# Spreading the scan's decay sums with one 32-row product per stage in place of four full-precision products

## The chip, the cores and the metric

The kernel runs on one core of one Trainium2 chip. The metric is the device time of one execution in microseconds (us): the median of several runs. A profiled execution of the same program gives the trace that is read below.

## What is computed

A three-layer network of width 1024 over 256 tokens, all in fp32: one block (a feed-forward, a mixer of forgetting attention and a gated delta rule, cross attention to a memory, a feed-forward) and then two layers of a second kind. The change lies in the mixer of these two layers, in the Mamba-2 scan, 32 heads of 64 channels in 4 groups, chunks of 128 tokens:

```python
def ssd_chunked(xdt, a, bm, cm):      # a = A*dt, (b, s, h)
    ...
    a_cum = jnp.cumsum(A, axis=2)     # within a chunk of 128 tokens
    diff = a_cum[:, :, :, None] - a_cum[:, :, None, :]
    decay = jnp.exp(jnp.where(causal, diff, -jnp.inf)).astype(dt_)
    cb = jnp.einsum("bclgn,bcsgn->bclsg", Cc, Bc)
    y_diag = jnp.einsum("bclsg,bclsgr,bcsgrp->bclgrp", cb, decay, X)
    decay_to_end = jnp.exp(a_cum[:, :, -1:] - a_cum).astype(dt_)
    ...
    y_off = jnp.einsum("bclgn,bcgrpn,bclgr->bclgrp", Cc, prev, jnp.exp(a_cum).astype(dt_))
    return (y_diag + y_off).reshape(b, s, h, p)
```

The matrix of decays needs, for every head, the running sum of `a` along the free axis, repeated on all 128 partitions; the running sum along the partitions is the other term of the difference.

## The kernel before

**Matrix products.** Weights stream from memory in chunks of 512 KB (`w_raw`, 4 buffers). ScalarE casts a chunk to `w_hi` (a rounded type, fp32r), VectorE forms the rest `w_lo`, and the activations stand split in the same way; each 128x128 block of weights is then three fp32r products of 256 columns (hi*hi, hi*lo, lo*hi) into the PSUM tile `acc`. A chunk is 24 such products, two "tiles" of 12. There are 4 buffers of `w_hi`/`w_lo`, and a chunk is split three chunks ahead of its use (step `split`, lines 2097 on ScalarE and 1429 on VectorE). Products of two plain fp32 operands are also used, for small things; each of them stands in the trace as two instructions.

**Order.** `order()` writes one plan, a list of steps, by running generators: the linear layers yield after every tile, and side work (`weave`, `spread`) is put between the tiles. Each engine then runs its own part of every step, in the order of the plan; engines meet only by counting semaphores. So a wait in one step holds everything that is behind it on that engine.

**The second mixer** (`hybrid_mixer_2`). The layer `first{L}` has ten blocks of four chunks (`FIRST_BLOCKS`); the six `xbc` blocks each start a convolution (line 1517 on VectorE, 16 products and sums in groups of four; 2155 and 2161 on ScalarE). After nine tiles the step `m2_dt` computes `dt` and `a`. The generator `ssd` is the scan: its first steps are taken at the tiles in `SCAN_AHEAD` (44 is `ss_cum`, 46 `ss_b`, the rest `ss_x`), and the others are woven into `gate_m`, `sc_b`, `gate_a` and `sc_out`.

**The scan.** 16 stages for each layer, one for each (group, chunk of tokens, half of the group), so four heads each. A pair of stages is laid over six tiles: decay of the one; a tile; mask, and the output of the stage before; a tile; decay of the other; a tile; mask and output; three tiles. In a stage:

- TensorE, `ss_decay` (line 1360; in the trace line 1015, `small<-consts_sb,m_a`): for each of the four heads, the column of `a` repeated 128 times is the stationary operand and the triangle `tri` the moving one, both fp32; all 128 output rows then hold the running sum of that head.
- ScalarE, `ss_decay` (2391, 2394, and 2399 where the stage is of the second chunk of tokens): four `Relu` of (sum along partitions minus that sum), one `Exp` over 512 columns, two `Exp` of the sums.
- VectorE, `ss_mask` (1994): times the masked `cb`.
- TensorE, `ss_out` (`small<-m_decay,m_xdt`, with `m_bc,m_state` in the second chunk), then VectorE, `ss_out` (2004 to 2011).

The running sums along the partitions come from `ss_cum` (PE `small<-m_a,consts_sb`, VectorE 1961, ScalarE 2370). The banks `small` are four PSUM buffers in a ring, `tmp` two SBUF buffers in a ring. Stages are numbered n0 to n15 below.

Of the kernel before, what the change touches and what calls it, by code (L numbers as in the profile page):

```python
# [7 lines left out]
F32R = mybir.dt.float32r  # L8
# [3 lines left out]
ADD, SUB, MUL, MAX, MIN = ALU.add, ALU.subtract, ALU.mult, ALU.max, ALU.min  # L12

P = 128
# [160 lines left out]
def pause(steps):  # L175
    for _ in range(steps):
        yield
# [63 lines left out]
def blk(bank, h):  # L241
    return bank[:, P * h:P * h + P]
# [6 lines left out]
class Kernel:  # L249
# [28 lines left out]
    def sb(self, name, shape, dtype=F32, stack=None):  # L278
        return (stack or self.ctx).enter_context(self.nc.sbuf_tensor(name, shape, dtype))
# [419 lines left out]

    def ssd(self, s):  # L700
        self.with_bank("ss_cum", s)
        yield
        self.with_bank("ss_b", s)
        yield
        for g in range(SSM_G):
            for i in range(2):
                self.with_bank("ss_x", s, g, i)
                yield
        stages = [(g, i, half) for g in range(SSM_G) for i in range(2) for half in range(2)]
        s.stages = stages  # L710
        self.step("ss_xe", s, 0)
        yield
        self.with_bank("ss_cb", s, 0, 0)
        yield from pause(3)
        late = None

        def output(st):
            yb = self.small.take()
            self.step("ss_out", s, st, yb)
            s.m.give(st.m)  # L720
            if st.ep:
                s.e_pair.give(st.ep)
            self.small.give(yb)

        for n, (g, i, half) in enumerate(stages):
            st = Scope()
            st.n, st.g, st.i, st.half, st.h0 = n, g, i, half, 8 * g + 4 * half
            bank = self.small.take()
            st.m = s.m.take()
            st.ep = s.e_pair.take() if i else None  # L730
            self.step("ss_decay", s, st, bank)
            self.small.give(bank)
            if i == 0 and half == 1:
                self.with_bank("ss_state", s, g)
            yield
            self.step("ss_mask", s, st)
            if late:
                output(late)
            late = st
            if half == 1 and n + 1 < len(stages):  # L740
                self.with_bank("ss_cb", s, *stages[n + 1][0:2])
            if half == 1 and i == 1 and g + 1 < SSM_G:
                self.step("ss_xe", s, g + 1)
            if half == 1:
                yield from pause(2)
            yield
        output(late)
        yield

    def hybrid_mixer_2(self, L, then):  # L750
        with ExitStack() as outer:
            osb = lambda n, s: self.sb(f"m2{L}_" + n, s, F32, outer)
            s = Scope()
# [5 lines left out]
            sb = lambda n, s_, d=F32: self.sb(f"m2{L}_" + n, s_, d, inner)  # L759
            s.cin = sb("conv_in", [P, 4, T + 3])  # L760
            s.dt, s.a, s.cum = (sb(n, [P, 2, SSM_H]) for n in ("dt", "a", "cum"))
            s.dt_tmp, s.to_end, s.e_a = sb("dt_tmp", [P, 2, SSM_H]), sb("to_end", [P, SSM_H]), sb("e_a", [P, SSM_H])
            s.b_rows, s.xdt = sb("b_rows", [P, 4, P]), sb("xdt", [P, 2, 2048])
            s.xe = sb("xe", [P, 512])
            s.state = [sb(f"state{i}", [P, 512])[:, :] for i in range(2)]
            s.cb = [sb(f"cb{i}", [P, P])[:, :] for i in range(2)]
# [242 lines left out]
def tensor_program(e, k, dry):  # L1009
    pe, dve, act = k.pe, k.dve, k.act  # L1010
    t = Lane(e, pe, dry)
    ident, ones, tri = k.const("ident"), k.const("ones"), k.const("tri")

    def mm(out, lhs, rhs, start):
        return e.matmul(out, lhs, rhs, start=start, stop=True, skip_group_check=True)  # L1015

    def wide(column):

        return column.to_broadcast([P, P])
# [307 lines left out]
    def ss_cum(s, bank):  # L1327
# [3 lines left out]
        mm(bank.buf[:, 32:64], tri, s.a[:, 1, :], True)  # L1331
        mm(bank.buf[:, 64:96], k.const("later"), s.a[:, 0, :], True).then_inc(pe.inc("ss_cum", s.L), 1)

    def ss_b(s, bank):
        t.wait_ge(act, "conv_silu", f"m2{s.L}4")
        t.wait_free(bank, dve, act)
        for g in range(SSM_G):
            done = e.transpose(blk(bank.buf, g), s.bc[:, g, 0:P], ident)
        done.then_inc(pe.inc("ss_b", s.L), 1)
# [14 lines left out]
            pe.inc("ss_cb", s.L, g, i), 1)  # L1354

    def ss_decay(s, st, bank):
        t.wait_ge(dve, "m2_a", s.L)
        t.wait_free(bank, dve, act)
        for n in range(4):
            done = mm(blk(bank.buf, n), wide(s.a[:, st.i, st.h0 + n:st.h0 + n + 1]), tri, True)  # L1360
        done.then_inc(pe.inc("ss_decay", s.L, st.n), 1)

    def ss_state(s, g, bank):
        t.wait_ge(dve, "ss_xe", s.L, g)
# [23 lines left out]
    def reuse(L):  # L1388
# [3 lines left out]
        consts_wait, operand_read, tile, fence, rms_cols, rms_rows, m1_gates, mem_load, gp_cum, gp_v, gp_norm,  # L1392
        gp_scale, gp_k, gp_decay, gp_attn, gp_beta_rows, gp_L, gi_x, gi_y, gi_update, gi_u, gi_w, gs_v, gs_o,
        gs_state, gs_norm, fox_cum, fox_scores, fox_turn, fox_values, ma_scores, ma_turn, ma_values, m2_dt,
        ss_cum, ss_b, ss_x, ss_cb, ss_decay, ss_state, ss_out, reuse)}
    for name, args in k.plan:
        if name in steps:
            steps[name](*args)
# [5 lines left out]
def vector_program(e, k, dry):  # L1404
    pe, dve, act = k.pe, k.dve, k.act
    v = Lane(e, dve, dry)
    ident = k.const("ident")
# [113 lines left out]
    def softplus_in(x, scratch):  # L1521

        e.tensor_scalar(scratch, x, -1.0, None, MUL).then_inc(dve.inc(), 1)
        v.wait_ge(dve)
        e.tensor_tensor(scratch, scratch, x, MIN).then_inc(dve.inc(), 1)
# [308 lines left out]
    def m2_start(s):  # L1834
        v.wait_ge(pe, "fence", s.fence)
        v.wait_ge(act, "fence", s.fence)
        v.wait_ge(dve, "fence", s.fence)
        e.memset(s.cin[:, :, 0:3], 0.0).then_inc(dve.inc(), 1)
        e.memset(s.cx[:, :, 0:2], 0.0).then_inc(dve.inc("m2_pad", s.L), 1)

    def m2_conv_in(s, b, acc, i, cin_free, r):
        v.wait_ge(pe, "chunk", i)
        v.wait_ge(*cin_free)
        v.wait_ge(act, "rms_rows_ready", r.n)
        e.tensor_tensor(s.cin[:, :, 3:3 + T], four(acc.buf), k.rows(r, 4), MUL).then_inc(  # L1845
            dve.inc("m2_conv_in", s.L, b), 1)
        dve.mark("acc", acc.n)
# [18 lines left out]
    def m2_dt(s, needs, r, bank):  # L1866
        b3 = bank.buf[:, 0:64].rearrange("p (i m) -> p i m", i=2)
        v.wait_ge(pe, "m2_dt", s.L)
        v.wait_ge(dve, "rms_inverse", r.n)
        for i in range(2):  # L1870
            e.scalar_tensor_tensor(out=s.dt[:, i, :], in0=b3[:, i, :], scalar=r.cols.buf[:, i:i + 1],
                                   in1=k.param(f"m_dt_bias_2{s.L}", 0, 32), op0=MUL, op1=ADD).then_inc(
                dve.inc("small", bank.n), 1)
        v.wait_ge(dve)
        softplus_in(s.dt[:, :, :], s.dt_tmp[:, :, :])
        dve.mark("m2_softplus_in", s.L)
        v.wait_ge(act, "m2_softplus", s.L)
        e.scalar_tensor_tensor(out=s.dt[:, :, :], in0=s.dt[:, :, :], scalar=0.0, in1=s.dt_tmp[:, :, :], op0=MAX,
                               op1=ADD).then_inc(dve.inc("m2_dt", s.L), 1)
        v.wait_ge(dve)  # L1880
        v.wait_ge(act, "m2_e_a", s.L)
        e.scalar_tensor_tensor(out=s.a[:, :, :], in0=s.dt[:, :, :], scalar=-1.0,
                               in1=s.e_a[:, :].unsqueeze(1).to_broadcast([P, 2, SSM_H]), op0=MUL,
                               op1=MUL).then_inc(dve.inc("m2_a", s.L), 1)

    def m2_short_scale(s, n, tmp, r):
        v.wait_ge(dve, "conv", f"m2{s.L}sc{n}", 2, 3)
        e.tensor_tensor(four(tmp.buf), four(tmp.buf), k.rows(r, 4), MUL).then_inc(dve.inc("m2_short", s.L, n), 1)
# [70 lines left out]
    def ss_cum(s, bank):  # L1959
        v.wait_ge(pe, "ss_cum", s.L)  # L1960
        e.tensor_copy(s.cum[:, :, :].rearrange("p i h -> p (i h)"), bank.buf[:, 0:64]).then_inc(dve.inc("ss_cum", s.L), 1)

    def heads(x):
        return x.rearrange("p (h d) -> p h d", h=8)
# [84 lines left out]
    def final(n, r, after):  # L2049
# [9 lines left out]
        mem_load, mem_taken, mem_k, gp_cum, gp_v, gp_norm, gp_scale, gp_k, gp_decay, gp_attn, gp_beta_rows, gp_L,  # L2059
        gi_part, gi_start, gi_update, gi_w, gs_v0, gs_v, gs_state, gs_norm, fox_cum, fox_scores,  # L2060
        fox_divide, fox_values, ma_q, ma_scores, ma_values, m2_start, m2_conv_in, m2_c, m2_x, m2_dt,
        m2_short_scale, m2_sc_b, m2_gate_m, m2_gate_a, m2_ya, reuse, m2_z, m2_yn, m2_merge, ss_cum, ss_x, ss_xe,
        ss_cb, ss_mask, ss_out, ple_split, ple_proj, ple_gate, final)}
    for name, args in k.plan:
        if name in steps:
# [6 lines left out]
def scalar_program(e, k, dry):  # L2072
    pe, dve, act = k.pe, k.dve, k.act
    a = Lane(e, act, dry)
# [293 lines left out]
    def ss_cum(s, bank):  # L2368
        a.wait_ge(dve, "ss_cum", s.L)
        e.activation(s.to_end[:, :], bank.buf[:, 64:96], ACT.Exp).then_inc(act.inc("ss_to_end", s.L), 1)  # L2370
        act.mark("small", bank.n)

    def ss_b(s, bank):
        a.wait_ge(pe, "ss_b", s.L)
        e.copy(s.b_rows[:, :, :].rearrange("p g n -> p (g n)"), bank.buf).then_inc(act.inc("ss_b", s.L), 1)
        act.mark("small", bank.n)
# [32 lines left out]
    def ple_gate(s, b, acc, i, r, after):  # L2409
# [7 lines left out]
        release, post_gain, hidden, conv_first, conv_silu, fox_v, gdn_z, m1_gates, mem_load, mem_taken, mem_v,  # L2417
        gp_beta, gp_cum, gp_square, gp_norm, gp_decay, gi_x, gi_y, gi_u, gs_norm, fox_scores, fox_turn,
        fox_values, ma_scores, ma_turn, ma_values, m2_start, m2_dt, m2_short_tmp, m2_sc_b, m2_gate_m, m2_gate_a,
        reuse, m2_z, m2_yn, m2_merge, ss_cum, ss_b, ss_state, ss_decay, ple_split, ple_gate)}  # L2420
    for name, args in k.plan:
        if name in steps:
            steps[name](*args)
# [129 lines left out]
```

## Time and profile before

| | |
|---|---|
| median of 3 runs | 2411.43 us (2409.94 to 2426.25) |
| the profiled execution | 2415.11 us, of which the span (first to last instruction) is 2413.3 us |
| mean granted TensorE clock | 0.971 of 2.4 GHz |
| TensorE busy | 2276.0 us, 94% of the span, 18686 products |
| VectorE busy | 1547.9 us, 64% |
| ScalarE busy | 1217.5 us, 50% |
| HBM read | 375.42 MB, 156 GB/s |
| scan of the first layer, n0 to n15 | 1141.3 to 1245.7 us of the span |
| scan of the second layer | 1947.9 to 2050.7 us |

In the rows, PE is TensorE's product stream, PEld its weight loads, DVE VectorE, ACT ScalarE. Products are pipelined: the time of one in a row (0.28 us for 256 columns) is longer than the distance to the next, so the distance between starts is what a product costs.

### The profile page before, as it was taken

What the parts mean: (1) busy time and instruction counts of PE and PEld (TensorE: products, weight loads), DVE (VectorE), ACT (ScalarE), POOL (GpSimd) and SP (SyncE); (2) the same over time, 40 slices, a digit from 0 to 9 for tenths busy, and PEclk for the clock granted to TensorE, in tenths of its full rate; (3) what the DMA queues carried; (4) which work ended last, traced back from release to release, by engine and by line L of the source; (5) the groups of instructions that cost most, each with busy time, mean ns of one, the idle gap of its engine ahead of it and who ended that gap; (6) DMA issues with size and microseconds to landing.
All of it is one profiled execution on the core that took longest, in us unless ns stands there. A gap on an engine that the chain in (4) does not pass through costs nothing.

```text
span 2413.3 us, 42670 instructions
## 1 busy us (share of the span) xinstructions
PE 2276.0 (94%) x18686; PEld 2228.1 (92%) x18686; DVE 1547.9 (64%) x2036; ACT 1217.5 (50%) x1626; POOL 6.0 (0%) x12
## 2 busy tenths in 40 slices
PE   7998899888999999998999999999999999999997
PEld 7998888788999899998898999999999989999997
DVE  5655675465664765577767666566557776667655
ACT  5444544355444544554766544454445466645443
POOL 0000000000000000000000000000000000000000
PEclk9998899998999999999999999999999999999998
DMA  7654331243655465455444656556545544455652
GB/s 212 194 180 140 106 104 62 73 146 98 188 187 184 140 201 186 145 168 156 124 131 160 190 182 191 173 152 202 190 157 158 162 134 126 147 190 176 198 187 84
DMA packets 261674, 379.23 MB, mean 157 GB/s; under 512 B 11536, under 2 KB 146704, under 8 KB 261360
## 3 DMA queue, kind: packets, MB, share of 16 engines
q1 hardware_dynamic: 260880, 373.69, 49.6%
q8 instruction: 146, 2.39, 0.4%
q0 software_dynamic: 608, 2.82, 0.4%
q14 instruction: 40, 0.33, 0.0%
HBM read 375.42 MB, written 1.05 MB: 156 GB/s over the span
## 4 chain that ended last, share of the span: by engine, by line
PE 76%; DVE 14%; ACT 7%; issue 2%; DMA 1%; ACTq 0%; SPq 0%; DVEq 0%
PE acc L1015 67%; PE small L1015 8%; DVE w_lo L1429 5%; ACT w_hi L2097 2%; DVE m_x L1517 1%; ACT squares L2118 1%; DVE squares L1449 1%; ACT xn_hi L2110 1%; DVE m_bc L1517 1%; DVE m_conv_out L1517 1%; DVE m_conv_in L1845 0%; DMA w_raw<-w_in_dram 0%; ACT m_x L2155 0%; DVE h L1478 0%; DMA h<-x_t_dram 0%
## 5 line engine op out<-in xcount | busy, mean ns | idle before, releaser
L1429 DVE TENSOR_TENSOR w_lo<-w_raw,w_hi 128x1024 fp32r<-128x1024 f32 x708 | 853.0, 1223 | 542.6 <-ACT w_hi L2097 541.6
L1015 PE MATMUL acc<-xn_hi,w_hi 128*128 128x256 f32 x3648 | 1043.7, 286 | 52.8 <-DVE w_lo L1429 43.5
L1015 PE MATMUL acc<-xn_lo,w_hi 128*128 128x256 f32 x3648 | 1027.1, 282 | 0.0
L1015 PE MATMUL acc<-xn_hi,w_lo 128*128 128x256 f32 x3648 | 1026.6, 281 | 0.0
L2097 ACT CAST w_hi<-w_raw 128x1024 fp32r<-128x1024 f32 x708 | 724.8, 1046 | 490.0 <-PE acc L1015 469.2
L1015 PEld LDWEIGHTS acc<-xn_hi,w_hi 128*128 128x128 f32 x3648 | 700.4, 192 | 60.2 <-DVE w_lo L1429 48.0
L1015 PEld LDWEIGHTS acc<-xn_lo,w_hi 128*128 128x128 f32 x3648 | 703.5, 193 | 1.5 <-issue 1.4
L1015 PEld LDWEIGHTS acc<-xn_hi,w_lo 128*128 128x128 f32 x3648 | 700.0, 192 | 0.0
L1015 PE MATMUL acc<-g_hidden_hi,w_lo 128*128 128x256 f32 x704 | 199.3, 283 | 0.0
L1015 PE MATMUL acc<-g_hidden_hi,w_hi 128*128 128x256 f32 x704 | 199.3, 283 | 0.0
L1015 PE MATMUL acc<-g_hidden_lo,w_hi 128*128 128x256 f32 x704 | 199.2, 283 | 0.0
L1015 PEld LDWEIGHTS acc<-g_hidden_lo,w_hi 128*128 128x128 f32 x704 | 134.5, 191 | 0.0
L1015 PEld LDWEIGHTS acc<-g_hidden_hi,w_hi 128*128 128x128 f32 x704 | 134.5, 191 | 0.0
L1015 PEld LDWEIGHTS acc<-g_hidden_hi,w_lo 128*128 128x128 f32 x704 | 134.5, 191 | 0.0
L2146 ACT ACTIVATE tmp<-tmp 128x512 f32<-128x512 f32 x66 | 41.7, 632 | 146.2 <-DVE tmp L1496 146.2
L1015 PE MATMUL acc<-f_hidden_hi,w_hi 128*128 128x256 f32 x352 | 99.7, 283 | 0.0
L1015 PE MATMUL acc<-f_hidden_hi,w_lo 128*128 128x256 f32 x352 | 99.6, 283 | 0.0
L1015 PE MATMUL acc<-f_hidden_lo,w_hi 128*128 128x256 f32 x352 | 99.6, 283 | 0.0
L1015 PE MATMUL acc<-m_yn_hi,w_hi 128*128 128x256 f32 x256 | 73.3, 286 | 6.1 <-DVE w_lo L1429 6.1
L1015 PE MATMUL acc<-m_yn_hi,w_lo 128*128 128x256 f32 x256 | 72.3, 282 | 0.0
L1015 PE MATMUL acc<-m_yn_lo,w_hi 128*128 128x256 f32 x256 | 72.3, 282 | 0.0
L1015 PEld LDWEIGHTS acc<-f_hidden_lo,w_hi 128*128 128x128 f32 x352 | 67.0, 190 | 0.0
(364 smaller groups left out, 3013.9 us busy)
## 6 DMA issues: line engine op xcount, KB each, us to landing
w_raw<-w_in_dram SPq DMA_DIRECT2D x188, 512.0 KB, 3.8
w_raw<-ffn_wg_dram SPq DMA_DIRECT2D x88, 512.0 KB, 4.6
w_raw<-ffn_wu_dram SPq DMA_DIRECT2D x88, 512.0 KB, 4.0
w_raw<-ffn_wd_dram SPq DMA_DIRECT2D x88, 512.0 KB, 3.8
w_raw<-ffn_w_gate_dram SPq DMA_DIRECT2D x44, 512.0 KB, 4.7
w_raw<-ffn_w_up_dram SPq DMA_DIRECT2D x44, 512.0 KB, 4.2
w_raw<-ffn_w_down_dram SPq DMA_DIRECT2D x44, 512.0 KB, 3.9
w_raw<-m_w_out_dram SPq DMA_DIRECT2D x32, 512.0 KB, 4.5
```

The costliest lines, as they stand in the source:

```text
L1015: return e.matmul(out, lhs, rhs, start=start, stop=True, skip_group_check=True)
L1429: e.tensor_tensor(lo, k.raw_view(i), hi.bitcast(F32), SUB).then_inc(dve.inc("w_lo", i), 1)
L1449: e.tensor_tensor(sq[:, 0:2, :], sq[:, 0:2, :], sq[:, 2:4, :], ADD).then_inc(dve.inc(), 1)
L1517: e.scalar_tensor_tensor(out=c.dst[:, i, :], in0=c.src[:, i, n:n + T], scalar=k.param(c.weight, c.n_tiles * n + c.tile0 + i), in1=c.dst[:, ...
L2097: e.copy(k.w_hi[i % SPLIT][:, 0:c.nk * c.nc], k.raw_view(i)).then_inc(act.inc("w_hi", i), 1)
L2110: e.activation(s.x.hi[:, i, :], s.src[:, i, :], ACT.Copy, scale=k.param(s.gain, i)).then_inc(act.inc("xn_hi", s.n, i), 1)
L2118: e.activation(k.sq[:, :, :], s.src, ACT.Square).then_inc(act.inc("squares", s.n), 1)
L2146: e.activation(g, g, ACT.Silu).then_inc(act.inc("hidden_silu", name, b), 1)
```

## The change

The running sums of all heads are computed once for each layer, as rows: for each n in 0..3, 32 rows (16 quadruples of heads, twice) of 128 sums, so 32 x 512 in one bank. ScalarE copies that to `tmp` rounded to fp32r, and VectorE writes `cum_rows`: minus the rounded part in rows 0 to 15, the rest (sum minus rounded part) in rows 16 to 31; the factor 0 or 1 is a column of the constant `later`. `pick` has, in column q, -1 in row q and +1 in row 16+q. A stage's product has `pick`'s column repeated 128 times as the stationary operand (32 rows) and `cum_rows` as the moving one (512 columns), both fp32r.

```diff
     def ssd(self, s):
         self.with_bank("ss_cum", s)
+        tmp = self.tmp.take()
+        self.with_bank("ss_rows", s, tmp)
+        self.tmp.give(tmp)
         yield
...
+            s.pick, s.cum_rows = sb("pick", [P, 16], F32R), sb("cum_rows", [P, 512], F32R)
+            s.a_rows = sb("a_rows", [P, 4, 2, 16])
...  TensorE
+    def ss_rows(s, tmp, bank):
+        t.wait_ge(dve, "m2_a_rows", s.L)
+        t.wait_free(bank, dve, act)
+        for n in range(4):
+            done = mm(bank.buf[0:32, P * n:P * n + P], s.a_rows[:, n, :, :].rearrange("p d q -> p (d q)"), tri, True)
+        done.then_inc(pe.inc("ss_rows", s.L), 1)
...
     def ss_decay(s, st, bank):
-        t.wait_ge(dve, "m2_a", s.L)
-        t.wait_free(bank, dve, act)
-        for n in range(4):
-            done = mm(blk(bank.buf, n), wide(s.a[:, st.i, st.h0 + n:st.h0 + n + 1]), tri, True)
-        done.then_inc(pe.inc("ss_decay", s.L, st.n), 1)
+        q = 8 * st.i + st.h0 // 4
+        t.wait_ge(dve, "m2_pick", s.L)
+        t.wait_ge(dve, "ss_rows", s.L)
+        t.wait_free(bank, dve, act)
+        mm(bank.buf, s.pick[0:32, q:q + 1].to_broadcast([32, P]), s.cum_rows[0:32, :], True).then_inc(
+            pe.inc("ss_decay", s.L, st.n), 1)
...  VectorE: in m2_start, at the end of m2_dt, and after ss_cum
+        e.tensor_tensor(s.pick[0:32, :], ident[0:32, 16:32], ident[0:32, 0:16], SUB).then_inc(
+            dve.inc("m2_pick", s.L), 1)
...
+        v.wait_ge(dve)
+        every4 = s.a[:, :, :].rearrange("p i (q n) -> p n (i q)", n=4)
+        for d in range(2):
+            e.tensor_copy(s.a_rows[:, :, d, :], every4).then_inc(dve.inc("m2_a_rows", s.L), 1)
...
+    def ss_rows(s, tmp, bank):
+
+        v.wait_ge(act, "ss_rows", s.L)
+        e.scalar_tensor_tensor(out=s.cum_rows[0:32, :], in0=bank.buf[0:32, :], scalar=k.const("later")[0:32, 15:16],
+                               in1=tmp.buf[0:32, 0:512], op0=MUL, op1=SUB).then_inc(dve.inc("ss_rows", s.L), 1)
+        dve.mark("small", bank.n)
+        dve.mark("tmp", tmp.n)
...  ScalarE, after ss_cum
+    def ss_rows(s, tmp, bank):
+        a.wait_ge(pe, "ss_rows", s.L)
+        a.wait_free(tmp, dve, act)
+        e.copy(tmp.buf[0:32, 0:512].bitcast(F32R), bank.buf[0:32, :]).then_inc(act.inc("ss_rows", s.L), 1)
```

## Rows read from the trace of the kernel before

**Rows 1.** The page: span and busy times by engine.
```profile
span 2413.3 us, 42670 instructions
PE 2276.0 (94%) x18686; PEld 2228.1 (92%) x18686; DVE 1547.9 (64%) x2036; ACT 1217.5 (50%) x1626; POOL 6.0 (0%) x12
```
**Rows 2.** By stretch, both scans: us, then PE, PEld, DVE, ACT, POOL busy, clock, DMA.
```profile
1152.00:1250.00 98.00, 98.00 (x851) 92.00 (x852) 67.38 (x107) 66.27 (x126) 0.00 (x0) 1.00 0.42 125
1957.00:2055.00 98.00, 98.00 (x852) 92.00 (x851) 67.39 (x107) 66.35 (x126) 0.00 (x0) 1.00 0.41 125
```
**Rows 3.** The chain in order of time: start, us, what; pieces of one pair.
```profile
1156.64 0.89 PE small L1015 x8
1157.53 1.38 PE acc L1015 x12
1158.91 0.59 PE small L1015 x8
```
**Rows 4.** PE's groups by shape: count, busy us, mean ns.
```profile
L1015 PE MATMUL small<-consts_sb,m_a 128*128 128x128 f32 x256 | 33.7, 274 | 0.0
...
L1015 PE MATMUL small<-m_xe,m_b_rows 128*128 128x512 f32 x16 | 8.2, 594 | 0.0
```
**Rows 5.** Timeline of PE at 503 us: fp32r products of 512 columns.
```profile
503.12 0.40 PE L1015 MATMUL acc<-w_hi,memn_hi 128*128 128x512 f32 x1
...
506.10 0.39 PE L1015 MATMUL acc<-w_hi,memn_lo 128*128 128x512 f32 x1
```
**Rows 6.** Timeline: PE's wait for n0 in the first and the second layer.
```profile
1151.32 0.44 PE L1015 MATMUL small<-m_decay,m_xdt 128*64 128x128 f32 x4 [3.01 <-DVE m_decay L1994]
...
1956.39 0.44 PE L1015 MATMUL small<-m_decay,m_xdt 128*64 128x128 f32 x4 [1.46 <-DVE m_decay L1994]
```
**Rows 7.** Waits in 1152 to 1250 us: total, times, longest.
```profile
ACT w_hi L2097 <- PE acc L1015: 11.3, 6, 3.0
...
PEld small L1015 <- DVE m_decay L1994: 0.3, 2, 0.2
```
**Rows 8.** Timeline around stage n8, the tightest, of PE, ACT and DVE.
```profile
1194.22 1.05 PE L1015 MATMUL small<-consts_sb,m_a 128*128 128x128 f32 x8
...
1197.90 1.28 ACT L2394 ACT_TABLE_LOAD   x1
...
1199.86 0.69 DVE L1994 TENSOR_TENSOR m_decay<-m_decay,m_cb 128x512 f32<-128x512 f32 x1 [1.88 <-ACT m_decay L2394]
...
1202.39 0.66 PE L1015 MATMUL small<-m_decay,m_xdt 128*64 128x128 f32 x8
```
**Rows 9.** Timeline of DVE: its first instruction after `m2_dt`.
```profile
1004.06 1.23 DVE L1429 TENSOR_TENSOR w_lo<-w_raw,w_hi 128x1024 fp32r<-128x1024 f32 x1 [1.59 <-ACT w_hi L2097]
```
**Rows 10.** Timeline around `ss_cum`, of DVE and ACT.
```profile
1061.34 0.22 DVE L1961 COPY m_cum<-small 128x64 f32<-128x64 f32 x1
...
1061.68 1.04 ACT L2097 CAST w_hi<-w_raw 128x1024 fp32r<-128x1024 f32 x1
1062.61 0.59 ACT L2375 COPY m_b_rows<-small 128x512 f32<-128x512 f32 x1
...
1062.75 1.23 DVE L1429 TENSOR_TENSOR w_lo<-w_raw,w_hi 128x1024 fp32r<-128x1024 f32 x1 [1.20 <-ACT w_hi L2097]
```
**Rows 11.** PE's waits in 1052 to 1070 us.
```profile
PE acc L1015 <- DVE w_lo L1429: 0.7, 2, 0.4
```
**Rows 12.** DVE's group of 512 columns with a scalar.
```profile
L1478 DVE SCALAR_TENSOR_TENSOR h<-mem_f,h 128x512 f32<-128x512 f32 x8 | 5.5, 686 | 0.1
```
**Rows 13.** Engines by stretch: two waits of PE, and what follows each.
```profile
1116.00:1119.00 3.00, 0.74 (x6) 0.54 (x5) 1.47 (x2) 2.45 (x4) 0.00 (x0) 1.00 0.00 0
...
1119.25:1122.66 3.41, 3.41 (x18) 3.41 (x17) 3.41 (x8) 0.00 (x0) 0.00 (x0) 0.50 0.58 155
...
1148.00:1152.00 4.00, 0.99 (x12) 0.62 (x11) 3.58 (x7) 3.97 (x9) 0.00 (x0) 1.00 0.46 130
1152.00:1156.00 4.00, 4.00 (x34) 4.00 (x35) 3.51 (x7) 3.25 (x7) 0.00 (x0) 1.00 0.49 132
```

More of the change, by code:

```diff
@@ L1394, in tensor_program @@
         gs_state, gs_norm, fox_cum, fox_scores, fox_turn, fox_values, ma_scores, ma_turn, ma_values, m2_dt,
-        ss_cum, ss_b, ss_x, ss_cb, ss_decay, ss_state, ss_out, reuse)}
+        ss_cum, ss_rows, ss_b, ss_x, ss_cb, ss_decay, ss_state, ss_out, reuse)}
     for name, args in k.plan:
@@ L2061, in vector_program @@
         fox_divide, fox_values, ma_q, ma_scores, ma_values, m2_start, m2_conv_in, m2_c, m2_x, m2_dt,
-        m2_short_scale, m2_sc_b, m2_gate_m, m2_gate_a, m2_ya, reuse, m2_z, m2_yn, m2_merge, ss_cum, ss_x, ss_xe,
+        m2_short_scale, m2_sc_b, m2_gate_m, m2_gate_a, m2_ya, reuse, m2_z, m2_yn, m2_merge, ss_cum, ss_rows, ss_x, ss_xe,
         ss_cb, ss_mask, ss_out, ple_split, ple_proj, ple_gate, final)}
@@ L2419, in scalar_program @@
         fox_values, ma_scores, ma_turn, ma_values, m2_start, m2_dt, m2_short_tmp, m2_sc_b, m2_gate_m, m2_gate_a,
-        reuse, m2_z, m2_yn, m2_merge, ss_cum, ss_b, ss_state, ss_decay, ple_split, ple_gate)}
+        reuse, m2_z, m2_yn, m2_merge, ss_cum, ss_rows, ss_b, ss_state, ss_decay, ple_split, ple_gate)}
     for name, args in k.plan:
```

## The prediction

> **What bounds the kernel now.** I read the page first: TensorE is busy for 94% of the span, VectorE for 64%, ScalarE for 50% [rows 1]. That is a mean over many stages, so I next read the busy times of the stretches that hold the two scans. From n0's output to the end of the scan TensorE is busy for 98.00 of 98 us in either layer, at full clock, while VectorE has 67.4 and ScalarE 66.3 us of work [rows 2]. The chain of waits says the same: it is one sequence of TensorE pieces, in which a stage's decay products stand as a piece of 0.89 us, between tiles of 12 products at 1.38 us and outputs at 0.59 us [rows 3]. The other engines wait for TensorE there: ScalarE's cast of the next weights waits 11.3 us in all for products to release a buffer, and TensorE's weight loads wait 0.3 us in all for a mask [rows 7]. So in these 98 us a microsecond taken from TensorE is a microsecond of the span, until something else comes late.
>
> Two places are different. Ahead of n0's output TensorE stands for 3.01 us in the first layer and 1.46 us in the second, and what it waits for is n0's mask on VectorE [rows 6]. And in `first{L}` TensorE waits for split weights behind the convolutions, for instance 0.7 us at two places just after `ss_cum` [rows 11].
>
> **The decay product.** Removed: 4 products of two instructions in each of 16 stages and 2 layers, 128 products, 256 instructions, 33.7 us busy [rows 4]. That is 1.05 us a stage, but with the tail of the last one, which overlaps the next tile; its true price is the piece of the chain, 0.89 us [rows 3]. I take this one.
>
> Added: one fp32r product of 512 columns, of 32 rows. The trace has fp32r products of 512 columns with 128 rows: 14 instructions start from 503.12 to 506.10 us with 13 distances, (506.10 - 503.12) / 13 = 0.23 us each [rows 5]. Whether 32 rows cost less, no row shows. The plain fp32 product of 512 columns bounds it from above: two instructions for one product, 8.2 us for 16 instructions, so 1.02 us busy for a product [rows 4], or about 0.86 us without the tail of 0.16 us that the decay group also had (1.05 - 0.89). From below I take 0.06 us, a quarter of 0.23, which would be so if the price went with the rows. I take 0.23, the row with the same type and columns; ends 0.06 and 0.86. The saving is 0.89 - 0.23 = 0.66 us a stage, between 0.03 and 0.83.
>
> **Which stages keep it.** n0 and n1 issue ahead of TensorE's long wait for n0's mask. In the timeline of the first layer VectorE works without a break up to its part of `gate_m`'s second block, and that block's sigmoid and a cast stand in front of n0's `Relu` on ScalarE, so the mask does not come sooner because two pieces of TensorE are shorter: the wait grows from 3.01 to some 4.3 us, and in the second layer from 1.46 to 2.8 us. I count nothing for these four stages; if they counted it would be 2.6 us more. n2 to n15 in both layers, 28 stages, give 28 x 0.66 = 18.5 us.
>
> Is something else late there? The nearest is n8. Its decay starts at 1194.22, ScalarE is held by a table load at 1197.90, its mask ends at 1199.86 + 0.69 = 1200.55, and its output starts at 1202.39 [rows 8]: 1.84 us to spare. The decays of n8 and n9 lie between the start and the output, so TensorE arrives 1.3 us earlier. Even if n8's mask did not move, 0.5 us would be left. The other stages, read in the same way, have more. The split weights are ready ahead of their use in this stretch: the cast waits 11.3 us for free buffers, and no wait of TensorE for `w_lo` is among its waits [rows 7]. The busy times allow it: 98 - 9.2 = 88.8 us stay for 67.4 us of VectorE and 66.3 us of ScalarE [rows 2]. So TensorE remains the bound.
>
> **What is added ahead of the scan.**
> - `a_rows`: two copies of 128x64 at the end of `m2_dt` on VectorE, each about the 0.22 us of the copy of the same size [rows 10], together with their wait for `a` some 0.5 us. VectorE stands idle for 1.59 us just behind `m2_dt`, waiting for a cast [rows 9], so they cost nothing; without that cover, 0.5 us a layer. `pick` is one instruction of 16 columns behind the fence, at most 0.2 us beside ScalarE's first cast: nothing.
> - `ss_rows` on TensorE: four plain fp32 products of 128 columns, 8 instructions like the ones of a decay: 0.89 us [rows 3], behind `ss_cum`. TensorE waits 0.7 us just after it for weights [rows 11], so some 0.2 us of it is not covered.
> - `ss_rows` on ScalarE: a copy of 512 columns out of PSUM, 0.59 us [rows 10]. Both ScalarE and VectorE come to `ss_cum` at 1061.3 to 1061.7 us, behind a convolution [rows 10], and TensorE had its sums long before; so they don't wait for TensorE here, and the copy pushes the cast at 1061.68 and all behind it by about 0.55 us (copies overlap by their tails).
> - `ss_rows` on VectorE: one instruction of 512 columns, 0.69 us [rows 12], which waits for ScalarE's copy. Behind it are the split of the next weights, the products of `m_cx` and the next convolution. But VectorE is idle for 1.20 us there, waiting for the cast [rows 10]; the cast comes 0.55 us later, and 0.6 us of idle time hold most of the instruction.
>
> The late casts reach TensorE at its 0.4 us wait a few tiles on, so I take 0.6 us a layer. It is 0 if a later wait swallows it, and 0.89 + 0.59 + 0.69 + 0.5 = 2.7 us if nothing overlaps. Sum for two layers: 1.2 us, between 0 and 5.4. The added waits on VectorE's `m2_pick` and `ss_rows` are met 80 us ahead of the first decay, and one more turn of each ring moves no release in the scan.
>
> **Sum.** 2415.1 (the profiled execution) - 18.5 + 1.2 = 2397.8 us. The median of the runs shown is 3.7 us below the profiled execution, so 2394.1 us for the median, -0.72%.
>
> **The rivals.**
>
> *A, the clock.* TensorE's waits before n0's output get longer by 1.3 us each. A wait of 2.26 us inside 1116 to 1119 us was followed by 3.41 us at a granted clock of 0.50, in which 18 products went through where 3.41 / 0.115 = 30 would have (0.115 being 1.38 / 12): 12 x 0.115 = 1.4 us lost; the wait of 3.01 us at 1148 left the clock at 1.00 [rows 3, 13]. If the longer waits pull the clock to 0.50 in both layers: +2.8 us, 2397 us. The Trainium skill, "TensorE: Matmul & The Clock Gate", section "HAM oscillation — how this bites in real kernels", says that waits between bursts of products send the array back to half its clock; by that rule the longer wait costs this, and the trace agrees at one of the two places. Against: the stretch at 3.01 us kept its clock. Other low stretches may equally fall away.
>
> *B, ScalarE takes over.* With the scan at 88.8 us, ScalarE's table loads beside the sigmoids of `gate_a` (n7 to n11) hold the masks of n8 and its neighbours, and part of the gain turns into waits for masks. It decides when n8's spare 1.84 us is gone, that is when its mask comes 0.5 us later relative to its decay than now. Were a third of the 18.5 us lost: 2400 us. For it: VectorE waits for ScalarE's `Exp` at n8 for 1.88 us [rows 8], so ScalarE is already the slower of the two. Against: the spare time of all others.
>
> *C, slower: the product is no cheap one.* If a 32-row product with a repeated column goes through as the plain fp32 one of 512 columns does, 0.86 us, the stage saves 0.03 us, 28 of them 0.8 us, and the rows cost 1.2 to 5.4 us ahead of it: 2411.4 + 0.4 to + 4.6, some 2414 us. It decides at a price of 0.85 us for the product. For it: nothing in the trace has 32 rows or a repeated fp32r column. Against: both operands are of the type of rows 5, and every fp32r product there is one instruction.
>
> *D, more.* n0 and n1 also pay, or the price goes with the rows: 28 x 0.83 + 2.6 - 1.2 = 24.6 us, 2387 us.
>
> **How the numbers follow.** The forecast as summed (2391 to 2396): 0.60. A, 0.15; B, 0.13; C, 0.07; D, 0.05. The range leaves out C and the far end of D and takes in A, B and 3 us for the unknown cost of the rows: 2389 to 2404. A measurement of this kernel tells about 1%, 24 us, from no change; the whole of the removed products is 32 x 0.89 = 28.5 us, so a gain over 1% needs nearly all of it: 0.03 (the end of D). Slower by over 1% needs 24 us that no case has: 0.02. Within 1%: 0.95.
>
> **What would show it.** In the changed kernel's profile: TensorE's products 18686 - 256 + 32 + 16 = 18478, its busy time some 17 us less. In the chain the pieces of 0.89 us between tiles are 0.23 us. Each scan from n0's output to its end is about 9 us shorter, with TensorE still busy throughout. The waits before n0's output are near 4.3 and 2.8 us. ScalarE's copy and VectorE's instruction stand behind `ss_cum`, and chunks just behind come some 0.6 us later. The prediction is wrong if the new product is over 0.3 us, if waits for `m_decay` appear at n8 or elsewhere in the scan, if n0's mask comes earlier, or if the scan's gain is given back in `z`.

## The result and the profile after

The changed kernel runs at 2403.94 us (median of 20 runs, 2394.04 to 2414.27), beside 2410.6 us for the kernel before (20 runs): a ratio of 0.9972, interval 0.9959 to 0.9985. That is some 6.7 us less, between 3.6 and 9.9 us, where 17.3 us were forecast. The sign held, and so did the range of 2389 to 2404 us, at its very end; the size did not.

The page of the changed kernel, and the busy times of the second layer's scan, which answer [rows 1, 2]:

```profile
span 2399.2 us, 42264 instructions
PE 2259.6 (94%) x18478; PEld 2199.0 (92%) x18478; DVE 1550.1 (65%) x2044; ACT 1218.3 (51%) x1628; POOL 6.0 (0%) x12
```
```profile
1949.00:2042.00 93.00, 93.00 (x753) 81.89 (x753) 67.07 (x107) 65.88 (x124) 0.00 (x0) 1.00 0.43 132
```

The products are 18478, as counted, and TensorE has no idle time in the scan; what differs from the forecast is how much each stage gives. The span of the profiled execution is 14.1 us shorter, but 7.9 us of that lie ahead of the second layer kind: `w_dt`'s first product starts at 984.5 us where it did at 992.4 us, and nothing up to there was edited. The same mark lies between 983.4 and 995.5 us in the profiles of all the kernels below, in no order with their edits. So I compare stretches, not spans. The same holds for busy times: TensorE's fell by 16.4 us, near the 17 us of the forecast, but 9.1 us of that lie ahead of the mark (920.5 us busy up to 992.4 us before, 911.3 us up to 984.5 us now), and the two scans account for 6.8 us. That this sign came out is luck.

**The scan.** TensorE's products of `m_decay` with `xdt` are the outputs, 128 in a layer, and their first and last start mark the scan from n0's output to n15's. Before, both layers take 93.4 us (1151.3 to 1244.8 and 1956.4 to 2049.8 us). The changed kernel, by its two layers (columns: least, median and greatest ns, first to last start in us):

```profile
L1020 PE MATMUL small<-m_decay,m_xdt x128: 272/273/473, 1143.3 to 1234.6; 128*64 128x128 f32 x128
```
```profile
L1020 PE MATMUL small<-m_decay,m_xdt x128: 272/273/324, 1947.9 to 2036.6; 128*64 128x128 f32 x128
```

91.3 and 88.7 us: gains of 2.1 and 4.7 us, where 9.2 in each were forecast. From the first `w_dt` product to n0's output the time is 158.8 and 158.4 us, against 158.9 and 158.8 us before. Together 7.4 us less, close to the 6.7 us between the medians. Only the scans' part of it is firm: over all the profiles below, the stretch up to n0's output varies between 157.2 and 160.2 us.

**The price of the product.** The chain of waits in order of time in the changed kernel, answering [rows 3]:

```profile
1953.50 1.57 PE acc L1020 x12
1955.07 0.59 PE small L1020 x8
1955.66 1.61 PE acc L1020 x12
1957.27 0.43 PE small L1020
1957.69 1.58 PE acc L1020 x12
```

The piece is 0.43 us, not 0.23, and the tile behind it takes 1.58 us. Behind the four old products a tile took 1.38 us at one place in [rows 3] and 1.42 us at most others, such as this one of the kernel before:

```profile
1168.91 0.89 PE small L1015 x8
1169.81 1.42 PE acc L1015 x12
```

A stage's saving is 0.89 + 1.42 - 0.43 - 1.58 = 0.30 us, not 0.66. The timeline of TensorE around this product shows where the time is:

```profile
1956.87 0.28 PE L1020 MATMUL acc<-xn_lo,w_hi 128*128 128x256 f32 x1
1956.88 0.19 PEld L1020 LDWEIGHTS acc<-xn_hi,w_lo 128*128 128x128 f32 x1
1956.99 0.28 PE L1020 MATMUL acc<-xn_hi,w_lo 128*128 128x256 f32 x1
1957.20 0.18 PEld L1020 LDWEIGHTS small<-m_cum_rows,m_pick 32*128 32x128 f32 x1
1957.20 0.50 PE L1020 MATMUL small<-m_cum_rows,m_pick 32*128 32x512 f32 x1
1957.62 0.19 PEld L1020 LDWEIGHTS acc<-xn_hi,w_hi 128*128 128x128 f32 x1 [0.24 <-issue]
1957.62 0.39 PE L1020 MATMUL acc<-xn_hi,w_hi 128*128 128x256 f32 x1
...
1957.85 0.28 PE L1020 MATMUL acc<-xn_lo,w_hi 128*128 128x256 f32 x1
```

Among products of 128 rows, the next one's weight load starts beside the running product (1956.88, for the product that starts at 1956.99). The 32-row load starts only at 1957.20, together with its own product, and the load behind it only at 1957.62, again together with its product. Product starts are 0.11 us apart in a tile; here they are 0.21 (1956.99 to 1957.20), 0.42 and 0.23 us. In all 0.86 us where two plain starts would take 0.23: the product costs 0.63 us.

**The clock.** The wait for n0's mask, answering [rows 6], and the stretches behind it in the first layer, answering [rows 13]:

```profile
1143.29 0.69 PE L1020 MATMUL small<-m_decay,m_xdt 128*64 128x128 f32 x4 [3.47 <-DVE m_decay L2021]
```
```profile
1947.91 0.55 PE L1020 MATMUL small<-m_decay,m_xdt 128*64 128x128 f32 x6 [2.02 <-DVE m_decay L2021]
```
```profile
1143.00:1147.00 4.00, 3.71 (x20) 3.38 (x21) 3.27 (x7) 3.54 (x8) 0.00 (x0) 0.50 0.50 148
1147.00:1152.00 5.00, 5.00 (x34) 4.64 (x33) 3.13 (x3) 1.58 (x4) 0.00 (x0) 0.82 0.53 157
```

In the first layer the granted clock is 0.50 around the end of a wait of 3.47 us: from 1142.0 to 1148.8 us, so it fell 1.3 us before n0's output. This scan is 2.6 us longer than the second layer's, which ran at full clock.

**Ahead of the scan**, answering [rows 9, 10]: the two copies of `a_rows`, and the steps behind `ss_cum`.

```profile
994.72 0.34 DVE L1903 COPY m_a_rows<-m_a 128x64 f32<-128x64 f32 x2
996.27 1.22 DVE L1442 TENSOR_TENSOR w_lo<-w_raw,w_hi 128x1024 fp32r<-128x1024 f32 x1 [1.21 <-ACT w_hi L2124]
...
1053.49 0.22 DVE L1980 COPY m_cum<-small 128x64 f32<-128x64 f32 x1
1054.43 0.74 DVE L1985 SCALAR_TENSOR_TENSOR m_cum_rows<-small,consts_sb,tmp 32x512 fp32r<-32x512 f32 x1 [0.72 <-ACT tmp L2403]
1055.37 1.23 DVE L1442 TENSOR_TENSOR w_lo<-w_raw,w_hi 128x1024 fp32r<-128x1024 f32 x1 [0.21 <-ACT w_hi L2124]
```

Both lie in VectorE's idle time: it still waits 1.21 us for the cast behind the copies, and 0.21 us behind the new instruction.

### The profile page after: what moved, and what is told of

It reads as the page before. It is cut to its first block, busy times and chain, and to the rows that moved or that the text cites. A ratio compares the mean times of both kernels' runs of the same rounds, so it can differ in the third digit from the quotient of the medians.

```text
span 2399.2 us, 42264 instructions
## 1 busy us (share of the span) xinstructions
PE 2259.6 (94%) x18478; PEld 2199.0 (92%) x18478; DVE 1550.1 (65%) x2044; ACT 1218.3 (51%) x1628; POOL 6.0 (0%) x12
## 4 chain that ended last, share of the span: by engine, by line
PE 75%; DVE 15%; ACT 7%; issue 2%; DMA 1%; SPq 0%; ACTq 0%; DVEq 0%
PE acc L1020 67%; PE small L1020 7%; DVE w_lo L1442 5%; ACT w_hi L2124 2%; DVE m_x L1530 1%; ACT squares L2145 1%; DVE squares L1462 1%; ACT xn_hi L2137 1%; DVE m_conv_out L1530 1%; DMA w_raw<-ffn_w_gate_dram 1%; ACT m_x L2182 0%; DVE m_conv_in L1860 0%; DVE h L1491 0%; DVE tmp L1958 0%; DVE m_bc L1530 0%
## 5 line engine op out<-in xcount | busy, mean ns | idle before, releaser
L1020 PEld LDWEIGHTS acc<-f_hidden_hi,w_lo 128*128 128x128 f32 x352 | 67.7, 192 | 0.0
```

## The experiments

Two theories for the dear product. **S:** where the number of rows changes from one product to the next, the weight load starts late, so that a 32-row product among products of 128 rows pays for two late loads, its own and the one behind it. **R:** the fp32r product with a repeated column, or the wait ahead of it, is dear by itself. And **C** for the clock: the longer wait for n0's mask brings the low stretch. Scan times are first to last output start, first and second layer.

| kernel | scans, us | ratio to before (interval) |
|---|---|---|
| before | 93.4, 93.4 | 1 |
| changed | 91.3, 88.7 | 0.9972 (0.9959 to 0.9985) |
| e1_pad128 | 85.6, 84.8 | 0.9937 (0.9914 to 0.9960) |
| e2_twice | 92.1, 92.1 | 0.9990 (0.9971 to 1.0009) |
| e3_rows_only | 92.7, 92.7 | 0.9990 (0.9976 to 1.0003) |
| e4_pad_first_two_old | 83.3, 83.4 | 0.9924 (0.9904 to 0.9945) |
| e5_old_32rows | 98.6, 98.7 | one run, 2419.91 us |
| e6_pad64 | 88.8, 88.8 | one run, 2398.90 us |
| e7_first_two_old | 88.9, 88.7 | 0.9963 (0.9945 to 0.9981) |
| e8_change_again | 90.4, 88.7 | 0.9964 (0.9949 to 0.9979) |
| e9_tiles_only | 92.8, 92.7 | one run, 2414.27 us |
| e10_before_again | 93.4, 93.4 | one run, 2421.19 us |
| e11_rows_only_again | 92.8, 94.4 | one run, 2413.75 us |

Beside the single runs the kernel before took 2411.45 us (e5 and e6, median of 22) and 2420.07 us (e9 to e11, one run); these kernels serve for their profiles alone.

### e1_pad128: the product with 128 rows

```diff
-        e.tensor_tensor(s.pick[0:32, :], ident[0:32, 16:32], ident[0:32, 0:16], SUB)...
+        e.tensor_tensor(s.pick[:, :], ident[:, 16:32], ident[:, 0:16], SUB)...
+        e.tensor_tensor(s.cum_rows[:, :].rearrange(...), ident4, ident4, SUB)...      # zeros
...
-        mm(bank.buf, s.pick[0:32, q:q + 1].to_broadcast([32, P]), s.cum_rows[0:32, :], True)
+        mm(bank.buf, s.pick[:, q:q + 1].to_broadcast([P, P]), s.cum_rows[:, :], True)
```

> The change, but the product has 128 rows: the selecting column and the rows of sums are zero in rows 32 to 127. Theory S (the switch of the array from 128 rows to 32 and back exposes weight loads, so that the 32-row product costs 0.63 us where a product of its neighbours' shape costs 0.23): the product falls to 0.23 us, its piece of the chain from 0.42 to about 0.23 and the tile behind it from 1.57 to 1.38 us, the scan of the second layer is about 5.5 us shorter than in the changed kernel, the median some 10 us below the changed kernel (ratio to the kernel before about 0.993). Rival R (the repeated fp32r column or the wait ahead of the product makes it dear, the rows have nothing to do with it): 0.63 us as now, same time as the changed kernel (0.997).

0.9937, 15 us below the kernel before, as S had it (0.993) and not R (0.997). TensorE's timeline at the same product:

```profile
1959.71 0.28 PE L1020 MATMUL acc<-xn_hi,w_lo 128*128 128x256 f32 x1
1959.71 0.19 PEld L1020 LDWEIGHTS small<-m_cum_rows,m_pick 128*128 128x128 f32 x1
1959.82 0.39 PE L1020 MATMUL small<-m_cum_rows,m_pick 128*128 128x512 f32 x1
1959.82 0.19 PEld L1020 LDWEIGHTS acc<-xn_hi,w_hi 128*128 128x128 f32 x1
1960.05 0.28 PE L1020 MATMUL acc<-xn_hi,w_hi 128*128 128x256 f32 x1
```

The load now starts one product ahead, and 1959.82 to 1960.05 is the 0.23 us of [rows 5]. Four times the rows, a third of the price. The column is repeated here too, and the wait is the same, so R falls. The wait for n0's mask is 4.32 and 2.64 us, close to the 4.3 and 2.8 us that were forecast with a product of 0.23 us, and in both layers a low stretch of the clock lies at n0's output.

### e2_twice: each 32-row product issued twice

```diff
-        mm(bank.buf, s.pick[0:32, q:q + 1].to_broadcast([32, P]), s.cum_rows[0:32, :], True)
+        for n in range(2):
+            done = mm(bank.buf, s.pick[0:32, q:q + 1].to_broadcast([32, P]), s.cum_rows[0:32, :], True)
```

> The change, with each stage's 32-row product issued twice into the same bank. Theory S (only the switch is dear): the second product costs 0.23 us, so 28 x 0.23 = 6.4 us more than the changed kernel. Rival R (each such product costs 0.63 us by itself): 17.6 us more, above the kernel before.

Scans of 92.1 us against 88.7: (92.1 - 88.7) / 14 = 0.24 us for the second product. The chain has 0.66 us for the pair:

```profile
1965.08 0.66 PE small L1020 x2
1965.73 1.61 PE acc L1020 x12
```

So the dear part is paid once for a change of row count and not once for a product: S. The medians agree: 6.4 us more than the changed kernel would be 0.9999, inside the interval of 0.9971 to 1.0009, and R's 17.6 us more would be 1.0045, outside it.

### e3_rows_only: the rows prepared, the four old products kept

```diff
-        mm(bank.buf, s.pick[0:32, q:q + 1].to_broadcast([32, P]), s.cum_rows[0:32, :], True).then_inc(...)
+        for n in range(4):
+            done = mm(blk(bank.buf, n), wide(s.a[:, st.i, st.h0 + n:st.h0 + n + 1]), tri, True)
```

> The kernel before with all that the change adds ahead of the scan (a_rows, pick, ss_rows on three engines), but with the four full-precision products in each stage; the rows are not used. As predicted: 1.2 us slower than before, 0 to 5.4 us. Rival: the rows cost what is missing from the gain, some 10 us, ratio 1.004.

0.9990, interval 0.9976 to 1.0003: not the missing 10 us. The forecast of 1.2 us more (1.0005) lies outside this interval, but this kernel also gains from something else, as follows, so the interval alone does not price the rows. By stretches this profile is 0.1 us longer up to n0's output in the first layer and 0.8 us shorter in the second. What surprised is the scan: 92.7 us in both layers where the kernel before has 93.4, with the same products in it.

### e4_pad_first_two_old and e7_first_two_old: n0 and n1 as before

```diff
+        if st.n < 2:
+            for n in range(4):
+                done = mm(blk(bank.buf, n), wide(s.a[:, st.i, st.h0 + n:st.h0 + n + 1]), tri, True)
+            done.then_inc(pe.inc("ss_decay", s.L, st.n), 1)
+            return
```

e4 puts this into e1's kernel, e7 into the changed one.

> The 128-row product, but stages n0 and n1 of each layer keep the four full-precision products: they lie ahead of TensorE's wait for n0's mask, where their time is free. Theory C (the longer wait lowers TensorE's clock just behind it, as in the first layer of the changed kernel): the waits are back to 3.0 and 1.5 us, no low stretch in the scan, 1.5 to 4 us below the same kernel without this. Rival (the clock's low stretches fall where they will, the wait's length is not what sets them): no difference.

> The change with its 32-row product, but n0 and n1 of each layer keep the four full-precision products. Theory C (the longer wait for n0's mask lowers the clock behind it): waits of at most 3.1 us, no low stretch at the start of a scan, both scans near 88 us, and the median 1.5 to 4 us below the changed kernel. Rival: low stretches as often as in the changed kernel, no difference in the median.

> The changed kernel once more, unedited, on the same chip as the one without longer waits. Both theories: ratio to the kernel before of 0.997; theory C expects a low stretch of the clock at the start of a scan where the wait for n0's mask is above 3.1 us, and none where it is shorter.

The profiles look as theory C says: waits of 1.4 and 2.9 us in e4, 1.5 and 1.4 us in e7, none followed by a low clock, and scans without one. The medians show no gain: e7 has 0.9963 and the changed kernel run beside it 0.9964; e4 has 0.9924 beside e1's 0.9937, with intervals that overlap. They don't exclude one either: the intervals reach 3.6 to 5.5 us to each side, and C's gain was 1.5 to 4 us. In the profiles, e4 takes 159.8 + 83.3 = 243.1 us from the first `w_dt` product to n15's output in the first layer and 159.0 + 83.4 = 242.4 us in the second, e1 157.2 + 85.6 = 242.8 and 158.2 + 84.8 = 243.0. Here what e4 wins behind n0's output it has spent ahead of it; with one profile of each, and 3 us of spread in the stretch ahead, that is a description of these profiles and no cause.

Over the thirteen profiles, two scans each, there is a pattern. In 17 of 26, the clock is at 0.50 for 3.4 us some 14 us ahead of n0's output, just behind TensorE's wait for VectorE at `ss_cb`, and the wait for n0's mask is then 0.7 to 2.6 us. In the other 9 that stretch is missing and the wait is 2.9 to 4.3 us. A low stretch lies at n0's output in all 3 scans with a wait of 3.47 us or more (the changed kernel twice, e1), in 1 of the 6 between 2.9 and 3.1 us, in 1 scan with a wait of 2.64 us (e1), and in none with a wait of 2.0 us or less. The one of those six, in e11_rows_only_again, shows the price when nothing else differs: 94.4 us where the first layer of that run has 92.8. So the counts point to longer waits bringing low stretches, but it is not shown: three of the four scans of e4 and e7 had the earlier low stretch, with which the kernel before keeps its clock at n0's output too, and only e4's second layer, with 2.93 us, has neither. A low stretch of 3.4 us costs 1.4 to 1.6 us of a scan; the two of 6.8 us, in the first layers of the changed kernel and of e1, which begin 1.3 and 2.0 us ahead of n0's output, go with 2.6 and 2.3 us.

### e5_old_32rows: the old products, cut to 32 rows

This kernel leaves 96 of the 128 tokens out of every sum, so it computes something else, and only its time is of use.

```diff
-            done = mm(blk(bank.buf, n), wide(s.a[:, st.i, st.h0 + n:st.h0 + n + 1]), tri, True)
+            done = mm(blk(bank.buf, n), s.a[0:32, st.i, st.h0 + n:st.h0 + n + 1].to_broadcast([32, P]),
+                      tri[0:32, :], True)
```

> The kernel before with the four full-precision products of each stage cut to the first 32 of 128 rows (the sums then leave out the other 96 tokens). Nothing else is changed: no fp32r operand, no pick, one switch to 32 rows ahead of the 8 instructions and one back. Theory S (the switch of rows is what costs): the piece of 0.89 us and the tile behind it together grow by about 0.4 us, the scan from 93.4 to about 99 us. Rival (the cost belongs to the fp32r product with the repeated column): 93.4 us as before, or less if fewer rows are cheaper.

A quarter of the rows, and the scans are 5.2 and 5.3 us longer than before, 0.38 us a stage. TensorE's timeline:

```profile
1961.11 0.28 PE L1015 MATMUL acc<-xn_hi,w_lo 128*128 128x256 f32 x1
1961.31 0.96 PEld L1015 LDWEIGHTS small<-consts_sb,m_a 32*128 32x128 f32 x8
1961.32 1.15 PE L1015 MATMUL small<-consts_sb,m_a 32*128 32x128 f32 x8
...
1962.40 0.19 PEld L1015 LDWEIGHTS acc<-xn_hi,w_hi 128*128 128x128 f32 x1
1962.40 0.38 PE L1015 MATMUL acc<-xn_hi,w_hi 128*128 128x256 f32 x1
```

The same two late loads, each with the start of its own product, in plain fp32 and with nothing of the change in the kernel. The four products take one such switch in and one out.

### e6_pad64: 64 rows

This is e1's kernel with:

```diff
-        mm(bank.buf, s.pick[:, q:q + 1].to_broadcast([P, P]), s.cum_rows[:, :], True)
+        mm(bank.buf, s.pick[0:64, q:q + 1].to_broadcast([64, P]), s.cum_rows[0:64, :], True)
```

> As e1_pad128, but the product reads 64 of the 128 rows. Theory S in the form that any other row count than the neighbours' 128 exposes the loads: like the 32-row product, the piece 0.42 us and a scan of 88.7 us. Rival (only 32 rows do, or the cost goes with the rows left out): between 84.8 and 88.7 us.

```profile
1975.60 0.42 PE small L1020
1976.02 1.61 PE acc L1020 x12
```

Both scans take 88.8 us, as with 32 rows. The price does not go with the rows left out; 64 rows among neighbours of 128 cost the same.

### e9_tiles_only, e10_before_again, e11_rows_only_again: the missing 0.7 us

```diff
+            s.pick, s.cum_rows = sb("pick", [P, 16], F32R), sb("cum_rows", [P, 512], F32R)
+            s.a_rows = sb("a_rows", [P, 4, 2, 16])
             s.xe = sb("xe", [P, 512])
```

That is all of e9; e10 and e11 are the kernel before and e3 once more.

> The kernel before with the three new SBUF tiles reserved ahead of xe and never used. Theory P (the 0.7 us by which the scan is shorter with the rows prepared but not used comes from where the tiles of the scan lie): both scans 92.7 us. Rival (it comes from the added steps, or differs from run to run): 93.4 us.

> The kernel before once more, unedited. Theory P and the theory that the added steps do it: both scans 93.4 us again. Theory of run to run differences: another value, such as 92.7 us.

> The rows prepared and not used, once more, unedited. Scans of 92.7 us as in the first run if it belongs to the program; another value if it differs from run to run.

e10 repeats 93.4 us in both layers, and e9 has 92.8 and 92.7 us with tiles that nothing uses. e11's first layer has 92.8 us too (its second has the low stretch above). The edit of e9 changes nothing but where the tiles behind the three new ones lie, so 0.7 us a layer of the changed kernel's gain are put down to that. The chain of the kernel before has seven pieces of 36 products in the second layer's scan from n1 on, of which three took 4.24 to 4.27 us and four 4.09 to 4.11; in e9 all seven take 4.09 to 4.11 us. That is 0.5 of the 0.7 us. Why the place of a tile should matter, and of which tile, was not tried.

## Why the prediction was right or wrong

**What bounds the scan** was right. TensorE is busy throughout it, the other engines still wait for it, and every change of the product's price came out in the scan's length.

**The price of the added product** is the step that failed. "I take 0.23, the row with the same type and columns" was a row of products whose neighbours have the same shape. The change's own shape, 32 rows, stood beside it as a possible discount only. Measured: 0.63 us for the product, a saving of 0.30 us a stage in place of 0.66, so 28 stages give some 8 us and not 18.5. The cause is two late weight loads, at the change from 128 rows to 32 and back, a cost that the sum did not have. The prediction's own sign, a product of over 0.3 us, shows the miss. The bounds 0.06 and 0.86 held the price, but the value taken was the row's. That the median still lies in the range, by 0.06 us, is luck: 1.4 us gained by the place of the tiles, which no term foresaw, and up to 2.6 us lost to a low clock are both more than that margin. The trace of before had the sign of it, in a shape of 64 columns: the output piece of 0.59 us in [rows 3] is followed by a tile of 1.61 us, where 1.38 and 1.42 are usual. I read the piece and not the tile behind it.

```profile
1159.49 1.61 PE acc L1015 x12
```

It also had changes of the row count itself. The scores of the forgetting attention are products of 64 rows among others of 128, in plain fp32:

```profile
383.93 0.19 PEld L1015 LDWEIGHTS acc<-memn_hi,w_lo 128*128 128x128 f32 x1
384.05 0.28 PE L1015 MATMUL acc<-memn_hi,w_lo 128*128 128x256 f32 x1
...
384.25 0.29 PEld L1015 LDWEIGHTS small<-m_fk,m_fq 64*128 64x128 f32 x2
384.26 0.49 PE L1015 MATMUL small<-m_fk,m_fq 64*128 64x128 f32 x2
384.67 0.30 PEld L1015 LDWEIGHTS small<-consts_sb,m_fox_neg_ls 128*128 128x128 f32 x2
384.67 0.49 PE L1015 MATMUL small<-consts_sb,m_fox_neg_ls 128*128 128x128 f32 x2
```

The load of 384.25 us and the one of 384.67 us start with their own products, and the change costs 0.21 us between starts (384.05 to 384.26) where 0.12 is usual there. Rival C's "nothing in the trace has 32 rows" was true, but these rows could have priced the change.

The removed products were priced by their piece alone; with the tile behind them, 0.04 us longer than the plain 1.38, they are 0.93 us. The Trainium skill, "TensorE: Matmul & The Clock Gate", section "Why this matters for your kernels", says that a single product of 32 rows takes as long as one of 128. By that the price would have been 0.23 us as well; among neighbours of 128 rows the trace differs, 0.63 against 0.23 us, and the measurement decides.

**n0 and n1 count nothing**: right. With the padded product the waits are 4.32 and 2.64 us where 4.3 and 2.8 were forecast; with the dearer product they grew only to 3.47 and 2.02 us.

**Nothing else is late in the scan**: right. TensorE's product stream has no idle time from n0's output to n15's in the changed kernel or in e4, whose scans take only 83.3 and 83.4 us; no weight load waits more than 0.2 us for a mask, as before.

**The rows' cost of 1.2 us** is neither shown nor refuted. With the rows alone the ratio is 0.9990 (0.9976 to 1.0003), that is 2.4 us less than before (5.8 less to 0.7 more); 1.4 us of the gain come with the place of the tiles, which leaves 1.0 us less for the rows (4.4 less to 2.1 more), and 1.2 us more lies within. The instructions cost what was said (ScalarE 0.56 us, VectorE 0.74, the two copies 0.34 us together), and the cast does come about half a microsecond later (0.81 us behind the start of the copy of `m_cum`, where it was 0.34), but in the first layer TensorE's waits for `w_lo` just behind `ss_cum` come to 0.2 us and not to more than the 0.7 us of [rows 11].

**Rival A, the clock**, came true in part beside the main case: one low stretch in the first layer in both profiles of the changed kernel, 2.6 and 1.6 us where 1.4 was put to each layer, and none in the second. That the longer wait is its cause is not shown (see e4 and e7). B did not occur. C's product of 0.86 us did not occur, though its reason, "nothing in the trace has 32 rows", was the right place to look; the truth lies between it and the forecast.

**The sum as measured**, from the two profiles: the product 2 x (92.7 - 88.7) = 8.0 us, the tiles' place 2 x 0.7 = 1.4, up to n0's output 0.2 + 0.4 = 0.6 (within the spread of that stretch), the low stretch -2.6: 7.4 us, against 6.7 us (3.6 to 9.9) in the medians. With 128 rows in place of 32 the saving is the forecast one: e4's scans, which have no low stretch, are (92.7 - 83.4) / 14 = 0.66 us a stage shorter than those with the old products and the same tiles. e4, the fastest of all, is at 0.9924 (0.9904 to 0.9945), 18 us below the kernel before.

## What to carry to other kernels

Price a product among the neighbours it will have. In a stream of products of 128 rows, one of 32 or 64 rows costs some 0.4 us more than one of 128 rows, because its weight load and the next one start late. Padding it with zero rows to the 128 of its neighbours took that away here, at the cost of one instruction that writes the zeros once a layer. Where the shape must change, put all products of that shape together (a second one cost 0.24 us). And compare stretches between marks of two traces, not their spans: 7.9 of the 14.1 us between these two profiles lay ahead of the edit.

## What was not expected of the hardware

- A product of 32 rows among products of 128 costs 0.1 us more ahead of it (0.21 against 0.11 between starts), some 0.2 us more at its end (0.42 against 0.23) and 0.11 us more behind it; 64 rows cost the same. For the eight plain fp32 instructions of a stage, cut to 32 rows, the whole is 0.38 us. A second product of the same shape costs 0.24 us.
- Three SBUF tiles that are reserved and never used shorten each scan by 0.6 to 0.7 us.
- TensorE's granted clock falls to 0.50 of 2.4 GHz behind the wait at `ss_cb` in 17 of 26 scans and around the wait for n0's mask in 5, in one of them at both places and in 5 at neither; 3.4 us of it at the latter add about 1.5 us. The same kernel shows different places in different layers and executions.
